# Who adds the eighth square: the channel sum of five RMS norms

**Trace summary.** How to read it: one execution, slowest core, us unless ns; L and a number is a source line. 1 busy time by engine, 2 the same in 40 slices (tenths; PEclk the granted TensorE clock), 3 DMA queues, 4 the chain that set the end, 5 groups by cost and what they waited for, 6 DMA issues and landing times.

```text
span 2494.6 us, 35101 instructions
## 1 busy us (share of the span) xinstructions
PE 2428.6 (97%) x12519; PEld 1998.8 (80%) x12519; DVE 1246.1 (50%) x2230; ACT 632.7 (25%) x1275; POOL 1757.7 (70%) x1483
## 2 busy tenths in 40 slices
PE   6999999999999999999999999999999999999998
PEld 2677778888887768898988778788878888888996
DVE  5897757554437448362570123105664134643553
ACT  3213420000012422151521111114453101322441
POOL 5664367888987457767798766785554999877865
PEclk9999999999999999999999999999999999999999
DMA  6323225555532112333343211222112222232332
GB/s 263 127 76 129 79 95 176 196 187 183 198 103 76 47 68 93 102 101 101 102 140 118 85 64 64 85 95 66 60 52 96 98 95 99 93 102 93 101 102 84
DMA packets 73385, 267.74 MB, mean 107 GB/s; under 512 B 8240, under 2 KB 9024, under 8 KB 72768
## 3 DMA queue, kind: packets, MB, share of 16 engines
q1 hardware_dynamic: 60288, 215.97, 25.8%
q10 hardware_dynamic: 12992, 50.34, 5.8%
HBM read 262.08 MB, written 4.19 MB: 107 GB/s over the span
## 4 chain that ended last, share of the span: by engine, by line
PE 87%; DVE 7%; POOL 2%; ACT 1%; DMA 1%; issue 1%; ACTq 0%; DVEq 0%; SPq 0%; POOLq 0%
PE ps L458 20%; PE ps L459 20%; PE ps L460 20%; PE ps L855 4%; PE ps L859 4%; PE ps L858 4%; PE ps L689 2%; PE ps L690 2%; PE ps L691 2%; POOL lowers L2271 1%; POOL uppers L2268 1%; PE ps L710 1%; DMA ring<-in_stream 1%; PE ps L1344 1%; PE ps L1288 1%
## 5 line engine op out<-in xcount | busy, mean ns | idle before, releaser
L2268 POOL TENSOR_TENSOR uppers<-ring,ones 128x512 fp32r<-128x512 f32 x666 | 712.8, 1070 | 509.4 <-DMA ring<-in_stream 505.5
L2271 POOL TENSOR_TENSOR lowers<-ring,uppers 128x512 fp32r<-128x512 f32 x666 | 878.4, 1319 | 52.2
L458 PE MATMUL ps<-h_hi,uppers 128*128 128x264 f32 (+1 forms) x832 | 284.5, 342 | 4.2 <-DVE od_lo L3244 3.4
L459 PE MATMUL ps<-h_lo,uppers 128*128 128x264 f32 (+1 forms) x832 | 277.9, 334 | 0.0
L460 PE MATMUL ps<-h_hi,lowers 128*128 128x264 f32 (+1 forms) x832 | 277.7, 334 | 0.0
L458 PE MATMUL ps<-x_hi,uppers 128*128 128x512 f32 x672 | 275.5, 410 | 0.0
L459 PE MATMUL ps<-hid,uppers 128*128 128x512 f32 x704 | 274.4, 390 | 0.0
L458 PE MATMUL ps<-hid,uppers 128*128 128x512 f32 x672 | 262.7, 391 | 0.0
L460 PE MATMUL ps<-x_hi,lowers 128*128 128x512 f32 x672 | 262.0, 390 | 0.0
L459 PE MATMUL ps<-x_lo,uppers 128*128 128x512 f32 x672 | 262.0, 390 | 0.0
L460 PE MATMUL ps<-hid,lowers 128*128 128x512 f32 x672 | 261.5, 389 | 0.0
(11 more groups left out here) (454 smaller groups left out, 4907.6 us busy)
## 6 DMA issues: line engine op xcount, KB each, us to landing
ring<-in_stream SPq DMA_DIRECT2D x389, 512.0 KB, 3.4
sq<-in_ada_late ACTq DMA_DIRECT2D x20, 512.0 KB, 3.4
rs<-in_ada_late ACTq DMA_DIRECT2D x20, 512.0 KB, 5.7
big<-in_ada_late ACTq DMA_DIRECT2D x16, 512.0 KB, 4.6
big<-in_stream SPq DMA_DIRECT2D x13, 512.0 KB, 16.0
gate<-in_ada_rest ACTq DMA_DIRECT2D x12, 512.0 KB, 3.4
big<-in_ada_rest ACTq DMA_DIRECT2D x12, 512.0 KB, 4.1
hbuf<-in_stream SPq DMA_DIRECT2D x4, 512.0 KB, 7.0
```

Source lines behind the costliest of these rows:

```text
L458: pe.matmul(out, upper, hi, start=start, stop=False)
L459: pe.matmul(out, upper, lo, start=False, stop=False)
L2268: pool.tensor_tensor(uppers[:, s, at], w[:, at], ones[:, 0:1].broadcast_to((P, UNIT // 2)), ALU.mult)\
L2271: pool.tensor_tensor(lowers[:, s, at], w[:, at], uppers[:, s, at].bitcast(F32), ALU.subtract)\
```

**Old kernel.**

| what | value |
|---|---|
| median of 3 runs | 2497.47 us |
| the profiled execution, its time and its span | 2496.79 us, 2494.6 us |
| TensorE busy | 2428.6 us, 97% of the span |
| VectorE busy | 1246.1 us, 50% |
| ScalarE busy | 632.7 us, 25% |
| GpSimd busy | 1757.7 us, 70% |

**Computes.**

```python
def rms_norm(t, w):
    tf = t.astype(jnp.float32)
    y = tf * lax.rsqrt(jnp.mean(tf * tf, axis=-1, keepdims=True) + NORM_EPS)
    return (y * w.astype(jnp.float32)).astype(t.dtype)

x = x + g1[:, None, :] * y                              # residual after a mixer
h = modulate(rms_norm(x, ffn_norm[layer]), sh2, sc2)    # h * (1 + scale) + shift
x = x + g2[:, None, :] * swiglu(h, ffn_w1[layer], ffn_w2[layer])
```

**Modification.** For every norm but the last, `sum_square` now does nothing for k = 0, adds the first two squares straight from SBUF for k = 1, and goes on to k = 7, which it adds to `tail_sum` in place. That keeps the number of increments at seven. TensorE then needs one product only. ScalarE's squares wait for one increment less, since the count starts one chunk later, and the shifted tiles wait for the sixth increment, which is again chunk 6.

```diff
@@ square_sum (TensorE) @@
                 pe.wait_ge(sem("x_summed"), (KC - 1) * (NORMS[st] + 1))
+                if st != "nf":
+                    pe.matmul(ps[:, 6, :], ones[:, :], tail_sum, start=True, stop=True).then_inc(full[6], 1)
+                    return
                 pe.matmul(ps[:, 6, :], ones[:, :], tail_sum, start=True, stop=False)
                 pe.wait_ge(sem("x_squared"), KC * (NORMS[st] + 1))
@@ raw_tile (TensorE) @@
-                    pe.wait_ge(sem("x_summed"), (KC - 1) * (NORMS[st] + 1))
+                    pe.wait_ge(sem("x_summed"), (KC - 1) * NORMS[st] + KC - 2)
@@ square (ScalarE) @@
-                    act.wait_ge(sem("x_summed"), (KC - 1) * n + k - 1)
+                    act.wait_ge(sem("x_summed"), (KC - 1) * n + (k - 1 if st in ("n0", "nf") else max(k - 2, 1)))
@@ sum_square (VectorE) @@
                 v = sq[:, k % 2, :]
+                if st != "nf":
+                    if k == 0:
+                        return
+                    if k >= 2:
+                        dve.wait_ge(sem("x_summed"), (KC - 1) * n + k - 1)
+                    so_far = sq[:, 0, :] if k == 1 else part if k < KC - 1 else tail_sum
+                    tt(part if k < KC - 2 else tail_sum, so_far, v, ALU.add).then_inc(sem("x_summed"), 1)
+                    return
@@ residual (VectorE) @@
-                    if k < KC - 1:
+                    if k < KC - 1 or st != "nf":
                         sum_square(st, k)
```

**Estimate beforehand.** TensorE's own work, 87% of the span, was taken as the bound. -0.5 (f0) - 0.15 (n1) - 0.45 (f1) + 4.95 (n2) + 0.75 (f2) = +4.6 us, giving 2502.1 us, range 2497.5 to 2507.5.

**After the run.** About level: a run takes 0.16% more time than it did.

The changed kernel takes 2501.75 us (median of 21 runs, 2499.31 to 2505.72) against 2497.47 us before (21 runs, 2493.26 to 2503.33). The ratio is 1.0016, with a 95% interval from 1.0009 to 1.0022: 4.0 us slower, between 2.2 and 5.5. The forecast was 2502.1 with a range of 2497.5 to 2507.5. The whole interval lies above 1, so it is a loss, though a small one: it lies inside the 5 us that the prediction counted as no change.

What follows compares the result with a forecast made beforehand.

Steps and rivals of the forecast that it cites:

- The product, 0.86 us: At each of five norms, the removed TensorE product gains 0.86 us where nothing waits, 4.3 us at most.
- f0, -0.5: At f0, the product's 0.86 us gained, 0.35 given back waiting for GpSimd at the start: net -0.5 (-0.9 to +0.7).
- n1, -0.15: At n1, TensorE waits 0.6 to 0.7 us for the addition, eating most of the 0.86: -0.15 (-0.9 to +0.3).
- f1, -0.45: At f1, the addition is ready early: 0.86 gained, less 0.4 for chunk 1's lock: -0.45 (-0.9 to -0.2).
- The price of a lock: Where a two-SBUF-input VectorE addition holds up GpSimd, GpSimd loses 0.4 us (bounds 0 and 0.69).
- n2, +4.95: At n2, TensorE waits for the late addition, +3.25, then works at low clock, +1.7: +4.95 (+2.05 to +7.6).
- f2, +0.75: At f2, TensorE waits for the addition, pause 1.4 us, no clock fall: +0.75 (to +1.9 if GpSimd interferes).
- The sum: Over the five changed norms, the effects add up to +4.6 us, giving a forecast of 2502.1 us.
- Slower, +6 and more: Rival: f2's stall also brings the low clock, or n2 loses two such stretches; +6 us and more, 28%.
- Less: Rival: n2's pause leaves the clock at 1.00, or both its additions slip past GpSimd; +0 to +3 us, 22%.
- The change doing what its words say: Rival: all five norms gain the full product, five times -0.86 us, giving 2493.2 us; 3%.

Runs made afterwards that it cites:

- the first trace: The first profiled execution of the changed kernel, with nothing further altered; it took 2499.84 us.
- the kernel whose pause is filled: The changed kernel plus 18 unused TensorE products ahead of n2's sum product: ratio 1.0016 against before, +4.0 us (1.7 to 6.0).
- the repeated run: The changed kernel timed and traced a second time, nothing altered: ratio 1.0018 against before, +4.5 us (2.2 to 6.7).
- only n2: The kernel before with the change made at n2 alone, run twice: ratios 1.0008 (+2.0 us) and 1.0014 (+3.5 us).
- no lock: The changed kernel with chunk 0's square written to PSUM, and n2's and f2's running sum kept there until the eighth addition: 1.0006 against before, +1.5 us.
- all first: The changed kernel with chunk 0's square in PSUM and every addition ahead of its chunk's split, two runs: 0.9971 (-7.2 us) and 0.9977 (-5.7 us) against before.
- the order alone: The kernel before, copy and two products kept, additions moved ahead of the splits except in n1 and the last norm: ratio 0.9996, -1.0 us.
- the eighth addition first: The changed kernel with VectorE's chunk 7 addition ahead of that chunk's cast and split: ratio 0.9993 against before, -1.8 us (-4.0 to +0.5).

**Why the prediction was right.**

The time came out 0.4 us from the forecast and inside its own range of 2500.5 to 2503.5. That it is so near is in part luck, since the runs bear the size of the whole out only to about 2 us. Step by step:

- **The product, 0.86 us.** f0 in the first trace, f1, and all five norms where every addition is first: from 4.49 (n2: 4.99) to 3.63. Right.
- **f0, -0.5.** -0.85 + 0.24 = -0.6 in the profiled execution, as forecast. But the step worked it out as if the phase of GpSimd were fixed. It had GpSimd ending a half 0.04 us behind the addition's due time, and said what a meeting would cost (1.1 us later). Four of six executions did meet: f0 then nets about +0.15. The value was right for one trace, and the mean of the kernel is worse than that by some 0.5 us.
- **n1, -0.15.** -0.19, by the forecast's mechanism: an addition of 1.54 us and a wait of TensorE behind it.
- **f1, -0.45.** -0.86 + 0.47 = -0.4. The price of a lock was taken at 0.4. With the eighth addition behind the split or absent, f1 starts after 3.97 to 4.00 us of waiting without chunk 1's lock and after 4.45 to 4.52 with it. Where the eighth addition comes first there is another lock: 4.31 and 4.32 without chunk 1's, 4.90 with it.
- **n2, +4.95.** +4.59. The waiting is 3.2 us as worked out (3.25): 3.24 in the kernel whose pause is filled. The low clock is 1.4 instead of 1.7, because part of the fall lay in the pause itself; where it lay behind the pause, in the repeated run, the crossing is +4.91. So the size taken from the earlier trace rows held for the changed kernel. That a fall can last twice as long was put at the upper end of the range (0 to 3.4), and it happened without the lock: 5.75 us.
- **f2, +0.75.** +0.82, and no low clock behind the pause of 1.45 us.
- **The sum.** +4.6 forecast, +4.2 in the ledger, +4.0 timed.

"Slower, +6 and more" fell: f2's clock stayed whole in every trace, and n2 lost one such stretch and not two in both traces of the changed kernel. The second half of this rival is a matter of chance all the same, as the longer fall without the lock shows. "Less" fell: n2's pause took the clock down in all five executions in which the whole of it stood (the change twice, only n2 twice, no lock). Its price of 22% leaned on there being one row with a pause and a fall; there was a second in the earlier trace rows, whose pause of 2.50 us has the low clock behind it (the line is shown at the end). The change doing what its words say was not to be had in this order, and it is what the kernel with every addition first and no lock at chunk 1 does: -0.86 at least at each norm.

What the forecast didn't see is how near the other sign was. It treated the addition's place behind the split as given by the change. The row that speaks of it was there to be read before: VectorE stands idle for 1.28 us ahead of the cast of every chunk of n2, waiting for ScalarE, while the square that the addition needs is ready 0.7 us into that wait.

A meeting costs VectorE about the rest of GpSimd's half: the addition that starts 0.02 us behind a half of 1.30 takes 1.82 us instead of 0.69, so 1.13 more. It costs GpSimd 0.45 us: from the start of its half to the next is 1.57 us behind such a meeting (368.45 to 370.02), and 1.12 without one. The Trainium skill, page "SBUF — State Buffer", section "SBUF: two separate sides", has whoever starts second wait for the whole instruction. For VectorE the traces come near it (1.13 us of the 1.28 that were left of the half); for GpSimd they don't, since it loses 0.45 us and not the addition's whole 0.69. The forecast went by the row and not by the rule, and that held.

What stays open: why the timed difference of the kernel without locks is 2.7 us below its ledger, and that of "all first" 1 to 2.6 us. The stretches outside the norms are untouched, and their falls of the clock come and go by themselves; no trace here ties one to a change. The ledger also leaves out the fall behind f1's pause. It lasts 3.4 us in five of the thirteen executions and 6.8 us in eight, of either kind for one and the same kernel (3.4 and 6.8 in the two of the changed kernel), and the work from the end of that pause to chunk 3's last product takes 5.6 to 7.1 us with it. The runs bear out the mechanism at each norm, and the size of the whole only to about 2 us.

**What to carry to other kernels.**

When an operation is moved to another engine, read where in that engine's queue it lands and not how busy the engine is: here 0.69 us of VectorE's time, on an engine that is busy for half of the span, cost 3.2 us of waiting at n2, and 2.3 us of the pause went when the addition no longer stood behind a split that was needed only later. Put such an operation into the gap in which the engine waits for somebody else's result. And price a stop of the engine that sets the time by what it costs behind as well, since TensorE took 1.4 us more for its own products after it (1.7 in the repeated run, 2.8 without the lock).

**What the runs showed of the hardware.**

- **Pauses of TensorE and its clock.** After 1.30, 1.45 and 2.05 us of standing still, in n2 and f2, the granted clock stayed at 1.00. After 4.26 to 4.45 us at n2 (four executions) the work behind ran at 0.50 for 2.8 to 3.4 us; after 3.24 us it did for 5.65 us. One execution had that shorter pause, and at f1 the fall lasts 3.4 or 6.8 us behind equal pauses (4.00 us before and with the order alone), so the longer fall can't be put down to the shorter pause. The low level doesn't wait for the pause to end either. In the first execution after, it is there when the product starts at 1291.06; in the repeated one it comes 0.7 us behind the product (1292.40):

```profile
1291.06:1293.86 2.80, 2.80 (x5) 1.57 (x6) 0.00 (x0) 0.69 (x1) 2.72 (x3) 0.50 0.69 287
...
1293.10:1296.50 3.40, 3.40 (x8) 2.32 (x7) 1.29 (x2) 1.84 (x3) 3.24 (x4) 0.50 0.39 159
```

- **How short a pause can be.** The thirteen executions have these pauses of TensorE of 1.2 us or more, from 150 us on and beside those named above: 1.2 to 1.6 us (f2, and elsewhere), never with a fall; 1.59 to 2.26 us around 1870, where a few small products stand just ahead of the pause, with a fall in ten of thirteen; 2.37 to 2.77 us at the start of f0's residual, with a fall in all thirteen. So 2.05 us, which n2 got away with, is no length to rely on. The rows are the work behind the pause of 2.50 us of the earlier trace rows, before, and behind the pause of 2.05 us that ends at 1871.94 with the eighth addition first:

```profile
338.26:341.30 3.04, 3.04 (x7) 2.45 (x8) 1.73 (x4) 1.21 (x2) 2.96 (x3) 0.50 0.23 88
...
1872.40:1875.70 3.30, 3.30 (x17) 3.30 (x16) 0.00 (x0) 0.00 (x0) 0.00 (x0) 0.50 0.00 0
```

- **Useless products keep it up.** With 18 of them in the pause the clock was 1.00 throughout, worth 1.37 us at n2.
- **Hundredths of a microsecond decide a meeting.** The same addition in the same program took 0.68 us when it began 0.01 us behind GpSimd's half, with that half at 1.84, and 1.82 us when it began 0.02 us behind, with that half at 1.30 and the next at 1.49. In all six executions with this addition behind f0's split it was so: 0.68 us at 0.01 (two), 1.80 to 1.82 us at 0.02 to 0.04 (four). So a forecast for an operation with two SBUF inputs beside a busy GpSimd should carry both values with a chance.
